# A hybrid decoder layer on eight cores: own buffers for the last inverse batch, and another order of the first stage

### Which function is being tuned?

```python
SEQ, N_META, GDN_HEADS, GDN_DK, GDN_CHUNK = 2048, 16, 4, 128, 64
# layer: h += norm(W_out [ GDN(u) ; SB(u) ]),  u = norm(h);  h += norm(ConvGLU_FFN(norm(h)))
def gated_deltanet(q, k, v, a, b, z, ...):
    q, k, v = split(silu(causal_dwconv([q, k, v])))          # l2norm of q and k
    decay = exp(where(incl, G[..., :, None] - G[..., None, :], -inf))
    A = where(strict, einsum("bhnid,bhnjd->bhnij", kb, kc) * decay, 0.0)
    T = triangular_solve(eye + A, eye, lower=True, unit_diagonal=True)   # the inverses
    u = einsum("bhnij,bhnjd->bhnid", T, vc * bc[..., None])
    w = einsum("bhnij,bhnjd->bhnid", T, kb * exp(G)[..., None])
    def step(S, inp):                                        # the recurrence over chunks of 64
        v_new = u_n - w_n @ S
        o = qd_n @ S + qk_n @ v_new
        S = S * gl_n + kd_n^T @ v_new
```

### What was edited?

The last inverse batch (`LATE`) is worked in the tiles `w_row` and `front_k`, which are free once all rows are scaled and all blocks of A are formed; its load no longer waits for the store of the batch before it. `schedule()` gets other durations (for all arms), and for arms a, b and d a priority table each; the weights of the long tiles become kinds of their own (WS1, WL1). Arms c, e and f keep the old priorities.

```diff
+    LATE = len(BATCHES) - 1 if len(BATCHES) > 1 else None
...
-        COLS = [0.40 + 0.0020 * (COLUMNS - j) * (j + 1) for j in range(COLUMNS)]
+        COLS = [0.47 + 0.0024 * (COLUMNS - j) * (j + 1) for j in range(COLUMNS)]
...
-            "CV": [("DVE", 2.0)], "CVQ": [("DVE", 1.5)], "SIL": [("ACT", 0.6), ("DVE", 0.75)], "SO": [("SP", 0.5), ("DMA", 1.2), ("LAG", 2.0)],
+            "X2": [("PE", 0.6), ("ACT", 0.5), ("DVE", 0.75)], "H": [("DVE", 0.3)],
+            "CV": [("DVE", 2.3)], "CVQ": [("DVE", 1.4)], "SIL": [("ACT", 0.6), ("DVE", 0.6)], "SO": [("SP", 0.5), ("DMA", 1.2), ("LAG", 2.0)],
...
-            "A1": [("PE", 0.5), ("DVE", 0.6)], "A2": [("ACT", 3.2), ("DVE", 0.6), ("POOL", 2.3)],
-            "A3": [("PE", 1.0), ("DVE", 0.6), ("ACT", 1.2)], "TR": [("POOL", 1.2)],
+            "A1": [("PE", 0.7), ("DVE", 0.55)], "A2": [("ACT", 2.0), ("DVE", 0.6), ("POOL", 2.2)],
+            "A3": [("PE", 0.7), ("DVE", 0.8), ("ACT", 1.0)], "TR": [("POOL", 0.85)],
...
-            "F1": [("PE", 1.4), ("ACT", 0.5), ("DVE", 1.4), ("POOL", 3.6)], "MS": [("SP", 2.0), ("DMA", 0.5), ("LAG", 2.0)],
-            "LB": [("SP", 1.0), ("DMA", 2.5), ("LAG", 3.0)], "SI": [("SP", 1.0), ("DMA", 2.5), ("LAG", 2.5)],
+            "F1": [("PE", 1.2), ("ACT", 0.4), ("DVE", 1.4), ("POOL", 4.0)], "MS": [("SP", 2.0), ("DMA", 0.5), ("LAG", 2.0)],
+            "LB": [("SP", 1.0), ("DMA", 2.5), ("LAG", 4.0)], "SI": [("SP", 1.0), ("DMA", 2.5), ("LAG", 4.0)],
...
-            "T1": [("PE", 0.6), ("ACT", 1.5)], "T2": [("PE", 0.45), ("ACT", 0.7)], "T3": [("PE", 0.45), ("ACT", 0.7)],
-            "T4": [("PE", 0.6), ("ACT", 2.9)], "T5": [("PE", 1.1), ("ACT", 0.8)], "TO": [("DVE", 0.4)],
-            "KS": [("PE", 0.7), ("DVE", 0.9)], "SE": [("POOL", 1.1)], "SP": [("PE", 0.7), ("DVE", 0.8)],
-            "V": [("PE", 0.3), ("DVE", 0.5)], "O": [("PE", 1.5), ("ACT", 2.0), ("POOL", 1.5)], "D": [("DVE", 0.5)],
+            "T1": [("PE", 0.6), ("ACT", 1.2)], "T2": [("PE", 0.42), ("ACT", 0.58)], "T3": [("PE", 0.42), ("ACT", 0.56)],
+            "T4": [("PE", 0.65), ("ACT", 2.3)], "T5": [("PE", 1.2), ("ACT", 0.6)], "TO": [("DVE", 0.6)],
+            "KS": [("PE", 0.75), ("DVE", 0.7)], "SE": [("POOL", 1.1)], "SP": [("PE", 0.8), ("DVE", 0.7)],
+            "V": [("PE", 0.6), ("DVE", 0.6)], "O": [("PE", 2.2), ("ACT", 2.0), ("POOL", 1.1)], "D": [("DVE", 0.5)],
...
+        RANKS = {
+            None: {"PE": "O F1 KS V SP T1 T2 A3 OT X2 T4 A1 T3 QN2 T5 P FO",
+                   "DVE": "XS D A2 P KS A3 SIL V H SILQ F1 WS1 WS A1 X2 CV U SP QN2 CVQ TO OT FO",
+                   "ACT": "X1 T5 SIL X2 T3 O FO SILQ P XS A2 A3 T2 F1 T4 WS WS1 T1",
+                   "POOL": "F1 O XS TR QN2 QN1 C2 A2 SE WS ZF X1 CW ZC TRO ZO FO",
+                   "SP": "LB XL C SO ST FL SI C2 SPILL MS LX WL1 WL LC"},
+            "a": {"PE": "SP A3 T5 X2 F1 V T2 T1 FO OT KS T3 O A1 T4 P QN2",
+                  "DVE": "D P V KS XS F1 SP X2 OT SIL A2 CV WS1 FO A3 WS H SILQ CVQ A1 TO U QN2",
+                  "ACT": "X1 T1 SIL T5 T2 F1 P WS1 T3 WS FO X2 XS A2 T4 A3 O SILQ",
+                  "POOL": "ZF C2 A2 TR O CW XS X1 FO ZO SE ZC TRO QN2 F1 QN1 WS",
+                  "SP": "MS WL1 LB LX SI FL SO C2 XL C SPILL WL LC ST"},
+            "b": {"PE": "T5 F1 QN2 SP T3 A1 X2 T2 T1 A3 T4 P O V KS OT FO",
+                  "DVE": "D KS WS1 A2 A1 CVQ A3 H SIL X2 P FO QN2 XS F1 TO WS U OT SILQ SP CV V",
+                  "ACT": "FO X2 WS1 F1 T4 SIL T2 P XS O X1 A2 T1 T5 T3 WS A3 SILQ",
+                  "POOL": "A2 FO ZF QN1 X1 ZC QN2 O CW F1 TRO XS ZO TR SE C2 WS",
+                  "SP": "MS SI WL1 XL C2 LX C FL WL SO LC LB ST SPILL"},
+            "d": {"PE": "QN2 T4 T3 X2 V T2 F1 KS A3 SP A1 T1 T5 O OT P FO",
+                  "DVE": "SIL WS CVQ XS F1 OT A1 QN2 P A3 KS SILQ H CV D FO WS1 SP A2 TO V X2 U",
+                  "ACT": "X1 SILQ T5 F1 SIL WS T1 T4 X2 A2 T3 XS A3 T2 O WS1 FO P",
+                  "POOL": "X1 TRO SE WS C2 FO ZC ZO ZF XS TR QN1 CW A2 O QN2 F1",
+                  "SP": "XL LC SPILL FL MS WL C ST C2 WL1 SO LB LX SI"}}
+        RANK = RANKS.get(arm.tag, RANKS[None])
         RANK = {engine: {kind: n for n, kind in enumerate(kinds.split())} for engine, kinds in RANK.items()}
 
         def share_time(what):
             w = width(what[1]) + HX if what[0] == "P" else QW + (0 if LEAD else HX)
             per = 2 if what[0] == "P" and what[2] == AB else 3
-            return KT * per / SHARES * max(0.11, 0.00046 * w)
+            return KT * per / SHARES * max(0.11, 0.00048 * w)
...
-                return ([("PE", 0.8), ("ACT", 0.5)], [("PE", 0.8), ("ACT", 0.9), ("POOL", 1.0)], [("PE", 0.4), ("DVE", 1.0)])[what[2]]
+                return ([("PE", 1.3), ("ACT", 0.5)], [("PE", 1.3), ("ACT", 0.9), ("POOL", 1.6)], [("PE", 1.0), ("DVE", 1.0)])[what[2]]
...
         for i, (c0, c1) in enumerate(BATCHES):
-            add(("LB", i), ("MS", c1 - 1), ("SI", i - 1) if i else ("X2", min(4, NT - 1), 1))
+            add(("LB", i), ("MS", c1 - 1), ("XS", NT - 1) if i == LATE else ("SI", i - 1) if i else ("X2", min(4, NT - 1), 1))
             for j in range(PAIRS):
                 add(("U", i, j), ("U", i, j - 1) if j else ("LB", i))
             add(("SI", i), ("U", i, PAIRS - 1))
...
+        def rank_of(what):
+            if what[0] == "Q":
+                return "P"
+            if what[0] in ("WS", "WL") and what[1] < NL:
+                return what[0] + "1"
+            return what[0]
+
...
-                    lines.setdefault((engine, "P" if what[0] == "Q" else what[0], k), []).append(what)
+                    lines.setdefault((engine, rank_of(what), k), []).append(what)
...
-                    part_over[what, k] = end + 0.1
+                    part_over[what, k] = end + 0.12
...
-                        over[what] = end + 0.1
+                        over[what] = end + 0.12
...
         blk, inv, outer = m_.sb("blk", [P, S * S]), m_.sb("inv", [P, S * S]), m_.sb("outer", [P, S * S // 4])
-        inv_t = blk
+        flat_front = front_k[:].rearrange("p s h k -> p (s h k)")
+
+        def blk_of(i):
+            return w_row if i == LATE else blk
+
+        def inv_of(i):
+            return flat_front if i == LATE else inv
...
                 elif kind == "LB":
                     i, = a
                     n, last = blocks_in(i), BATCHES[i][1] - 1
-                    if i:
+                    if i == LATE:
+                        sp.wait_ge(front_ps, NC)
+                        sp.wait_ge(u_ok, NT - BLOCKS[0][1])
+                    elif i:
                         sp.wait_ge(inv_out[i - 1], 32)
                     else:
                         sp.wait_ge(tr_ok, 8)
-                    sp.dma_start(inv[0:n], eye_d.partition_broadcast(n)).then_inc(blk_in[i], 16)
+                    sp.dma_start(inv_of(i)[0:n], eye_d.partition_broadcast(n)).then_inc(blk_in[i], 16)
                     for s in range(2):
                         sp.wait_ge(m_out[s], 64 * ((last - s) // 2 + 1))
-                    sp.dma_start(blk[0:n], rows_of(i, m_d)).then_inc(blk_in[i], 16)
+                    sp.dma_start(blk_of(i)[0:n], rows_of(i, m_d)).then_inc(blk_in[i], 16)
                 elif kind == "SI":
                     i, = a
                     sp.wait_ge(inv_ok[i], 1)
-                    for dram, tile in ((t_d, inv), (tt_d, inv_t)):
+                    for dram, tile in ((t_d, inv_of(i)), (tt_d, blk_of(i))):
                         sp.dma_start(rows_of(i, dram), tile[0:blocks_in(i)]).then_inc(inv_out[i], 16)
...
-                m = blk[0:n].rearrange("p (j i) -> p j i", i=S)
-                t = inv[0:n].rearrange("p (i c) -> p i c", c=S)
+                m = blk_of(i)[0:n].rearrange("p (j i) -> p j i", i=S)
+                t = inv_of(i)[0:n].rearrange("p (i c) -> p i c", c=S)
                 part = outer[0:n, 0:below * cols].rearrange("p (i c) -> p i c", c=cols)
...
-                        nc.vector.tensor_copy(inv_t[0:rows].rearrange("p (c i) -> p c i", i=S),
-                                              inv[0:rows].rearrange("p (i c) -> p c i", c=S)).then_inc(inv_ok[i], 1)
+                        nc.vector.tensor_copy(blk_of(i)[0:rows].rearrange("p (c i) -> p c i", i=S),
+                                              inv_of(i)[0:rows].rearrange("p (i c) -> p c i", c=S)).then_inc(inv_ok[i], 1)
```

More of the change, by code:

```diff
@@ L174, in schedule @@
     def schedule():
-        COLS = [0.40 + 0.0020 * (COLUMNS - j) * (j + 1) for j in range(COLUMNS)]
+        COLS = [0.47 + 0.0024 * (COLUMNS - j) * (j + 1) for j in range(COLUMNS)]
         TAKES = {
[L181 to L184, removed]
-            "CV": [("DVE", 2.0)], "CVQ": [("DVE", 1.5)], "SIL": [("ACT", 0.6), ("DVE", 0.75)], "SO": [("SP", 0.5), ("DMA", 1.2), ("LAG", 2.0)],
+            "XL": [("SP", 0.5), ("DMA", 3.0), ("LAG", 2.0)], "C": [("SP", 1.5), ("DMA", 3.5), ("LAG", 2.0)], "CW": [("POOL", 0.4)],
```

(13 more changed lines are left out.)

### What did one profiled run look like?

One profiled execution on the slowest core, in us unless ns is written; L12 is line 12 of the kernel. 1 busy time (PEld: TensorE's weight loads), 2 busy tenths in 40 slices (PEclk: granted clock), 3 DMA queues, 4 the chain that ended last, 5 costly groups with the idle time before them and its releaser, 6 DMA issues. The chain is left out here.

```text
span 978.2 us, 15680 instructions; the slowest of 8 cores (864.5 to 978.2 us)
## 1 busy us (share of the span) xinstructions
PE 823.5 (84%) x5654; PEld 700.8 (72%) x5654; DVE 592.6 (61%) x1047; ACT 438.8 (45%) x964; POOL 366.2 (37%) x437
## 2 busy tenths in 40 slices
PE   2749999899898999789874999999999934689984
PEld 1648898788897887678652888888888823567772
DVE  2565799979888696876232343231423524699993
ACT  3555644567535543643442322221221243577762
POOL 3344536445336451542121031211202200278894
PEclk9959999999899976966695999999999957788886
DMA  5534556655144631622312240403200049688860
GB/s 159 192 98 117 149 154 176 162 144 155 51 119 122 153 79 49 160 76 50 77 49 80 79 130 1 129 8 122 88 5 1 1 134 264 206 264 283 286 235 24
DMA packets 116339, 118.21 MB, mean 121 GB/s; under 512 B 35660, under 2 KB 99148, under 8 KB 116248
## 3 DMA queue, kind: packets, MB, share of 16 engines
q1 hardware_dynamic: 116248, 117.06, 40.8%
HBM read 93.32 MB, written 23.72 MB: 120 GB/s over the span
## 5 line engine op out<-in xcount | busy, mean ns | idle before, releaser
L1445 PE MATMUL ag_ring<-ax_u,ag_kept 128*128 128x388 f32 (+7 forms) x816 | 146.1, 338 | 5.6 <-DVEq L1221 4.8
L1445 PEld LDWEIGHTS ag_ring<-ax_u,ag_kept 128*128 128x128 f32 (+1 forms) x816 | 127.7, 204 | 16.5 <-issue 8.1
L1445 PE MATMUL ag_ring<-ax_u,ag_left 128*128 128x388 f32 (+2 forms) x720 | 128.5, 335 | 3.0 <-ACT ag_stage L963 2.6
L1445 PEld LDWEIGHTS ag_ring<-ax_u,ag_left 128*128 128x128 f32 x720 | 119.4, 197 | 5.9 <-ACT ag_stage L963 3.1
L1184 DVE SCALAR_TENSOR_TENSOR ag_out<-ag_stage,ag_conv_w,ag_out 128x384 f32<-128x384 f32 (+2 forms) x144 | 101.7, 707 | 15.8 <-ACT ag_stage L963 11.7
L2049 PE MATMUL as_acc<-as_w_hi,ax_u 128*128 128x512 f32 x272 | 89.8, 404 | 11.0 <-DVE as_w_lo L1943 11.0
L1868 POOL TENSOR_TENSOR as_a_row<-as_a_row,as_c_row 128x768 f32<-128x768 f32 (+1 forms) x24 | 35.8, 1493 | 163.1 <-DVE as_c_row L1963 163.1
L2049 PE MATMUL as_acc<-ax_u,as_w_hi 128*128 128x384 f32 (+1 forms) x384 | 94.2, 331 | 0.0
L889 POOL TENSOR_TENSOR ag_state_e<-ag_state,ag_e_last 128x512 f32<-128x512 f32 (+1 forms) x33 | 36.7, 1113 | 108.5 <-DVE ag_state L1355 108.5
L2049 PEld LDWEIGHTS as_acc<-as_w_hi,ax_u 128*128 128x128 f32 x272 | 52.1, 191 | 25.1 <-DVE as_w_lo L1943 12.0
L2049 PEld LDWEIGHTS as_acc<-ax_u,as_w_hi 128*128 128x128 f32 x384 | 67.1, 189 | 2.8 <-issue 1.9
(11 more groups left out here) (274 smaller groups left out, 1791.7 us busy)
## 6 DMA issues: line engine op xcount, KB each, us to landing
af_w_more<-w_units SPq DMA_DIRECT2D x40, 512.0 KB, 5.3
ax_raw<-w_rows SPq DMA_DIRECT2D x22, 512.0 KB, 5.8
au_d<-ax_u SPq DMA_DIRECT2D x20, 512.0 KB, 4.6
ax_u<-au_d SPq DMA_DIRECT2D x6, 1536.0 KB, 11.5
ag_region<-aproj SPq DMA_DIRECT2D x32, 256.0 KB, 3.7
ax_raw<-h SPq DMA_DIRECT2D x13, 512.0 KB, 4.9
aproj<-ag_out SPq DMA_DIRECT2D x32, 192.0 KB, 2.1
ax_raw<-w_in SPq DMA_DIRECT2D x12, 512.0 KB, 4.1
```

The costliest lines, as they stand in the source:

```text
L1445: last = nc.tensor.matmul(to, weights(tile, wt)[:, k, 0:m], u[:, p, b % 2, k, cols], start=(j == 0), stop=(j == len(parts) - 1))
```

### How fast was the old version?

| | |
|---|---|
| time, median of 3 runs | 974.69 us (969.66 to 975.83) |
| the profiled execution: its own time, its span | 980.39 us, 978.2 us (core 6) |
| spans of arm a (cores 3, 6, 7) | 964.9, 978.2, 965.5 us |
| spans of arms d, b, c, e, f (cores 1, 2, 5, 4, 0) | 964.7, 956.0, 913.4, 906.6, 864.5 us |
| busy on core 6: PE, DVE, ACT, POOL | 84%, 61%, 45%, 37% |
| first matmul of the second stage, cores 6, 3, 7, 2, 1 | near 551, 550, 547, 467, 408 us |
| stores of the four inverse batches, core 6 | 190.7 us the first, 461.2 us the last |

### Did it help?

New time over old: 0.9949, so faster.

The changed kernel took 970.18 us (median of 16 runs, 962.77 to 973.4), the kernel before 975.53 us in the same runs; the ratio is 0.9949 (0.9926 to 0.9971). So it is 5 us faster, half a per cent, where 12 us were forecast.

The account below looks back on a forecast made before the run. The prediction took arm a (cores 3, 6 and 7, core 6 slowest) to set the time; 3 us from the buffers and 9 us from the order gave 12 us off 974.69 us, so 963 us, range 947 to 979 us.

Parts of the forecast that it names:

- must not lose, or they take over: Cores 1 and 2, at 964.7 and 956.0 us with new priorities: if they lose, they become the end.
- 3 us for the buffers: Arm a's first stage: own buffers remove a round trip of some 8 to 10 us, of which 3 us counted.
- 9 for the order: Arm a's first stage: new durations and priorities bring the recurrence nearly one chunk (two states) ahead, 9 us.
- the seam: Between inverse batches three and four: some 8 to 10 us in which no column can be eliminated, 3 us counted.
- Further on when the projections end: Arm a's recurrence over sections should be nearly one chunk ahead once projections end, 9 us.
- Durations nearer to the rows: In arm a's order: with its priorities they should bring the recurrence further on, together 9 us.
- The counter-case: Arm a's first stage: low-ranked front work on GpSimd and VectorE blocks lists, growing it by 15 us, to 990 us.

### Why the forecast of 12 us was wrong

**Main cause: the core next in line.** The forecast took 12 us off the time of the whole kernel, because arm a (cores 3, 6, 7) was the slowest and would gain 12 us. Arm a did gain: its slowest core fell from 972.0 to 953.1 us in the median of two different jobs, and by 7 to 13 us in the four jobs that ran its new program beside the kernel before. But core 1 (arm d) stood at 966.2 us before and stands at 967.0 us after, and with 2 us between longest span and time it holds the kernel at about 969 us, whatever arm a does. In 14 of 15 runs of the changed kernel core 1 or core 2 ended last. The forecast said that cores 1 and 2 "must not lose, or they take over". That was the step that failed: they take over without losing. Core 1's span of 964.7 us in the profiled execution was in the table of the profile before, and 964.7 + 2.2 (the 980.39 us of that execution less its span of 978.2) is 967 us, above the 963 us forecast. Runs agree: with 176 matmuls left out on each of cores 1 and 2 the changed kernel took 966.08 us, 1.0% under the kernel before in place of 0.5% (ratios 0.9899, 0.9860 to 0.9937, and 0.9949, 0.9926 to 0.9971: the intervals just overlap), and a core of arm a ended last in each of the six runs; with 66 left out on the same cores of the kernel before, nothing was gained (1.0019, 0.9974 to 1.0065). But even with cores 1 and 2 out of the way the gain was 9 us and not 12, as arm a's slowest core had 964.2 us in that job.

**Arm b lost.** Core 2 went from 956.0 to 965.5 us. With only the buffers added, on all arms, it was at 956.0 us; with the new order and without the buffers at 966.1 us, in the same job. So it is the order of arm b that costs 9 to 10 us. On its own this did not set the time, as core 1 was there too: with the old order and buffers on every arm but a the kernel took 970.33 us. The last state update of core 2, before and then after:

```profile
L1355 DVE TENSOR_TENSOR bg_state<-bg_state_e,bg_b_s x27: 414/686/690, 219.9 to 427.6; 128x512 f32<-128x512 f32 x25, 128x256 f32<-128x256 f32 x2
```

```profile
L1388 DVE TENSOR_TENSOR bg_state<-bg_state_e,bg_b_s x27: 414/686/689, 209.6 to 441.6; 128x512 f32<-128x512 f32 x25, 128x256 f32<-128x256 f32 x2
```

The recurrence starts 10 us earlier and ends 14 us later.

**The split of the sum: 3 us for the buffers, 9 for the order.** This was the wrong way round. With the buffers alone arm a gained 10 us and the whole kernel took 970.23 us, as fast as the full change. With the order alone arm a gained 1.5 us and the kernel was slower (1.0116), since core 1 went to 983.9 us. The 3 us were too few because only the seam was counted, and of it a part. In the kernel before core 6 copied batch three until 392.94 us and began the first column of batch four 12 us later:

```profile
404.98 0.17 DVE L1172 TENSOR_TENSOR ag_outer<-ag_blk,ag_inv 48x31 f32<-48x31 f32 x1
```

With the buffers and the old tables the last inverse was done 26 us earlier (433.8 in place of 459.4 us), as the load was there when VectorE first had room. On top of the buffers the new order took arm a from 962.2 us to 953.1 us in the changed kernel's own runs, or to 958.7 us in the two runs of its new program in the job of the 962.2 us, which the time of the kernel does not show.

**"Further on when the projections end": the order did the opposite.** The 9 us were to come from a recurrence that is nearly one chunk, two state updates, ahead when the projections end. On core 6, the last projection matmul and the state updates behind it, in the kernel before and then in the changed kernel (count, min/median/max ns, first to last start):

```profile
L1445 PE MATMUL ag_ring<-ax_u,ag_kept x816: 271/338/528, 28.5 to 460.0; 128*128 128x388 f32 x57, 128*128 128x128 f32 x39, 128*128 128x132 f32 x19, 128*128 128x260 f32 x15
L1355 DVE TENSOR_TENSOR ag_state<-ag_state_e,ag_b_s x11: 405/687/689, 462.3 to 510.0; 128x512 f32<-128x512 f32 x10, 128x256 f32<-128x256 f32 x1
```

```profile
L1478 PE MATMUL ag_ring<-ax_u,ag_kept x816: 226/338/532, 37.2 to 429.3; 128*128 128x388 f32 x57, 128*128 128x128 f32 x39, 128*128 128x132 f32 x19, 128*128 128x260 f32 x15
L1388 DVE TENSOR_TENSOR ag_state<-ag_state_e,ag_b_s x17: 420/687/690, 431.9 to 502.7; 128x512 f32<-128x512 f32 x16, 128x256 f32<-128x256 f32 x1
```

The projections end 31 us earlier, and 17 of the 33 updates are still to come instead of 11, on cores 3 and 7 as well. The recurrence also starts 42 us later (252.0 in place of 210.3 us), and the last inverse is copied at 456.4 us, only 3 us earlier than before. What is won is pace behind the projections: from 460 us the kernel before needs until 510.0 us for 11 updates, the changed kernel until 502.7 us for 12. It is with the buffers and the old order that the recurrence is further on: there the last projection matmul of core 6 is at 482.5 us, with four updates to come. Why the updates follow each other faster with the new order was not tested.

**The durations.** "Durations nearer to the rows" were counted as an advantage. By themselves they were a loss: with the buffers and the old priorities the kernel took 983.08 us, core 1 13 us longer than with the old durations. The new priorities with the old durations took 982.53 us. Only the pair is good, and that on arm a: on core 1 it is no better than the old pair (967.0 and 967.3 us), on core 2 worse.

**The counter-case** (the new lists block the front's work on arm a, 990 us) did not happen there; the loss came on arm b and, without the buffers, on arm d.

**Where arm a's gain lies, and what stays open.** In one execution of the changed kernel core 6 and core 7 ran the same program to 962.2 and 941.9 us. The first stage alone was 18 us apart (first matmul of the attention keys at 544.6 and 526.8 us). The stretches from 400 us of core 6 and then of core 7; columns: length, busy time of PE, weight loads, DVE, ACT, POOL, then the granted clock, DMA share and GB/s:

```profile
400.00:425.00 25.00, 22.77 (x139) 20.63 (x139) 17.33 (x44) 6.82 (x21) 5.91 (x4) 0.61 0.21 58
425.00:450.00 25.00, 22.04 (x226) 17.79 (x226) 18.67 (x43) 10.22 (x35) 5.55 (x5) 0.50 0.24 57
```

```profile
400.00:425.00 25.00, 22.09 (x217) 19.35 (x219) 20.34 (x51) 8.65 (x29) 6.68 (x6) 0.77 0.33 86
425.00:450.00 25.00, 19.85 (x274) 15.12 (x275) 19.44 (x47) 15.62 (x53) 6.74 (x7) 0.85 0.39 92
```

Core 6 had 0.61 from 400 us and 0.50 from 425 us, the latter the lower of the two levels (1.2 GHz), although TensorE was marked busy for 22 of 25 us; core 7 had 0.77 and 0.85. The Trainium skill (TensorE: Matmul & The Clock Gate, Part 1: The HAM clock gate) says that this gate lets through half of the clock's pulses or all of them, and nothing between. The 0.50 agrees; 0.61, 0.77 and 0.85 would then be means over a stretch. What decides which of two equal cores falls is open.

Only part of a core's gain need lie in the first stage, where the change acts. The profiled executions before and after, in us:

| | core 3 | core 6 | core 7 |
|---|---|---|---|
| first matmul of the attention keys | 551.1, 538.1 | 551.8, 544.6 | 547.1, 526.8 |
| from the last such matmul to the end | 190.4, 195.6 | 203.0, 194.2 | 195.0, 191.7 |
| span | 964.9, 957.1 | 978.2, 962.2 | 965.5, 941.9 |

Between the first and the last of these matmuls lie 223.4 us in all six. So of core 6's 16.0 us only 7.2 are the first stage's; 8.8 us lie behind the second stage, where the kernel is unchanged and the granted clock was 0.76 before and 0.86 after.

Arm a's own gain is thus between 7 us (973.1 to 966.5 us, in the job with 66 matmuls left out on cores 1 and 2) and 19 us (972.0 to 953.1 us, in two jobs). That cores 1 and 2 leave work out is not the reason for the smaller gains. In the profiled execution with 176 matmuls left out core 7 ended at 964.5 us and had its first matmul of the attention keys at 546.5 us, 19.7 us behind the 526.8 us above; the tiles in which cores 1 and 2 leave matmuls out begin at 859.9 and 888.7 us. The granted clock goes along with it: cores 6 and 7 had 0.925 and 0.928 in the median of the changed kernel's own runs, 0.910 and 0.915 with 176 matmuls left out, 0.901 and 0.903 with 66. Whether the clock is the cause, and whether the chip of a job sets it, no run here tells.

### What carries over to other kernels?

Where the cores are independent and the slowest counts, list the median span of every core with another program before pricing a change: the gain ends at the next one, here 6 us below. Compare a core's spans within one job; here the same program's slowest core lay at 953 us in one job and at 966 us in another. Price leaving a wait out by when the last result could be there, not only by the idle time at the seam. A priority table found for one set of durations is not an improvement of its own: keep it, its durations and its buffers together, and take it for each program only where that program's core gets faster.

### What was not expected of the hardware?

- Equal programs on cores of one chip ended 22 us apart in one execution (942.5, 946.5 and 964.5 us), at mean granted clocks of 0.931, 0.928 and 0.906.
- A row's mean duration of a matmul, 316 ns at 334 columns, is twice what one costs in a dense stretch: 66 took 10.14 us, 154 ns each. To price matmuls that are added or left out, divide a chain's piece by its count.
